# Gate and up products of a SwiGLU group multiplied side by side, in alternating PSUM banks

### What is the reference?

```python
def swiglu(h, w_gate, w_up, w_down):
    return (jax.nn.silu(h @ w_gate) * (h @ w_up)) @ w_down

def reference(x, ln_gains, ffn_w_gate, ffn_w_up, ffn_w_down, ...):
    for i in range(DEPTH):
        h = rmsnorm(x, ln_gains[i, 0])
        x = x + 0.5 * swiglu(h, ffn_w_gate[i, 0], ffn_w_up[i, 0], ffn_w_down[i, 0])
        ...
        h = rmsnorm(x, ln_gains[i, 2])
        x = x + 0.5 * swiglu(h, ffn_w_gate[i, 1], ffn_w_up[i, 1], ffn_w_down[i, 1])
    return rmsnorm(x, final_gain)
```

### What was edited?

For groups 1 to 10 of each FFN, the gate and the up product are computed by one routine. It goes through the same blocks (k, m), and in each it issues every one of the three matmuls first for the gate tile's bank and then for the up tile's bank. TensorE waits for both weight tiles and for both banks before the first of them, and reports both tiles as used after the last. Group 0 is as before.

```diff
@@ -388,6 +388,25 @@
                                       xg_hi[:, k, :], xg_lo[:, k, :], start=(k == 0 and m == 0), stop=(k == DC - 1))
                 last.then_inc(tile_used, 1)
 
+            def both_products(tiles, b):
+
+                his = [col_tile(w_hi, n) for n in tiles]
+                los = [col_tile(w_lo, n) for n in tiles]
+                for k in range(DC):
+                    for m in range(GM):
+                        cols = slice(m * P, (m + 1) * P)
+                        accs = [acc_bank(b + s)[:, m, :] for s in range(2)]
+                        for s in range(2):
+                            nc.tensor.matmul(accs[s], his[s][:, k, cols], xg_hi[:, k, :],
+                                             start=(k == 0 and m == 0), stop=False, skip_group_check=True)
+                        for s in range(2):
+                            nc.tensor.matmul(accs[s], his[s][:, k, cols], xg_lo[:, k, :], start=False, stop=False,
+                                             skip_group_check=True)
+                        for s in range(2):
+                            last = nc.tensor.matmul(accs[s], los[s][:, k, cols], xg_hi[:, k, :], start=False,
+                                                    stop=(k == DC - 1), skip_group_check=True)
+                last.then_inc(tile_used, 2)
+
             def row_product(n, src_hi, src_lo, first=False, final=False, halfway=None):
 
                 hi, lo = row_tile(w_hi, n), row_tile(w_lo, n)
@@ -412,12 +431,19 @@
                         weights(n, i)
                     if g0 + j >= 2:
                         pe.wait_ge(gate_scaled, g0 + j - 1 + 2 * i)
-                    column_product(n, b, norm if static else None)
-                    n = n0 + up_tile(j)
-                    weights(n, i)
+                    if static:
+                        column_product(n, b, norm)
+                        n = n0 + up_tile(j)
+                        weights(n, i)
+                        if g0 + j >= 2:
+                            pe.wait_ge(up_scaled, g0 + j - 1 + 2 * i)
+                        column_product(n, b + 1, stats_norm=norm)
+                        return
+                    un = n0 + up_tile(j)
+                    weights(un, i)
                     if g0 + j >= 2:
                         pe.wait_ge(up_scaled, g0 + j - 1 + 2 * i)
-                    column_product(n, b + 1, stats_norm=norm if static else None)
+                    both_products((n, un), b)
 
                 def down(j, i=0, first=False, final=False):
                     n = n0 + down_tile(j)
```

### What did one profiled run look like?

How to read it: one execution, slowest core, us unless ns; L and a number is a source line. 1 busy time by engine, 2 the same in 40 slices (tenths; PEclk the granted TensorE clock), 3 DMA queues, 4 the chain that set the end, 5 groups by cost and what they waited for, 6 DMA issues and landing times.

```text
span 914.7 us, 17376 instructions
## 1 busy us (share of the span) xinstructions
PE 896.7 (98%) x7431; PEld 887.6 (97%) x7431; DVE 563.5 (62%) x591; ACT 413.3 (45%) x439; POOL 30.4 (3%) x49
## 2 busy tenths in 40 slices
PE   6999999999999999999999999999999999999996
PEld 6999999999998899999999999999999999999996
DVE  6965545649877597455554985545646976456444
ACT  6653433345554565334332663433425664334323
POOL 1650000000000000000000000000000000000000
PEclk9999999999999999999999999999999999999998
DMA  7775555535534247645644476555552475645601
GB/s 264 233 241 183 177 190 182 172 106 184 185 139 140 92 147 268 218 153 181 207 160 138 141 244 215 183 184 183 175 192 93 131 247 179 218 151 179 220 9 47
DMA packets 119112, 158.96 MB, mean 174 GB/s; under 512 B 2528, under 2 KB 106016, under 8 KB 119072
## 3 DMA queue, kind: packets, MB, share of 16 engines
q1 hardware_dynamic: 118976, 158.34, 52.8%
q10 hardware_dynamic: 96, 0.03, 0.0%
HBM read 157.32 MB, written 1.05 MB: 173 GB/s over the span
## 4 chain that ended last, share of the span: by engine, by line
PE 95%; DVE 2%; ACT 1%; DMA 0%; issue 0%; ACTq 0%; DVEq 0%
PE psum L358 30%; PE psum L359 30%; PE psum L360 30%; PE psum L477 1%; PE psum L475 1%; PE psum L479 1%; PE psum L533 1%; PE psum L519 1%; PE psum L508 1%; DVE w_lo L797 1%; DMA gains_rows<-in_final_gain_dram 0%; ACT w_hi L643 0%; ACT scratch L779 0%; PE psum L368 0%; ACT soft L662 0%; PE psum L366 0%
## 5 line engine op out<-in xcount | busy, mean ns | idle before, releaser
L358 PE MATMUL psum<-xg_hi,w_hi 128*128 128x256 f32 x1536 | 436.9, 284 | 0.9 <-DVE w_lo L830 0.6
L359 PE MATMUL psum<-xg_lo,w_hi 128*128 128x256 f32 x1536 | 435.4, 283 | 0.0
L360 PE MATMUL psum<-xg_hi,w_lo 128*128 128x256 f32 x1536 | 435.3, 283 | 0.0
L797 DVE TENSOR_TENSOR w_lo<-raw,w_hi 128x2048 fp32r<-128x2048 f32 x148 | 338.6, 2289 | 28.4 <-ACT w_hi L643 28.3
L358 PEld LDWEIGHTS psum<-xg_hi,w_hi 128*128 128x128 f32 x1536 | 295.5, 192 | 3.4 <-issue 2.7
L359 PEld LDWEIGHTS psum<-xg_lo,w_hi 128*128 128x128 f32 x1536 | 295.6, 192 | 0.0
L360 PEld LDWEIGHTS psum<-xg_hi,w_lo 128*128 128x128 f32 x1536 | 295.5, 192 | 0.0
L643 ACT ACTIVATE w_hi<-raw 128x2048 fp32r<-128x2048 f32 x148 | 277.9, 1903 | 17.3 <-DMA raw<-in_ffn_w_down_dram 8.0
L359 PE MATMUL psum<-h_lo,w_hi 128*128 128x256 f32 x704 | 199.2, 283 | 0.0
L360 PE MATMUL psum<-h_hi,w_lo 128*128 128x256 f32 x704 | 198.9, 282 | 0.0
L358 PE MATMUL psum<-h_hi,w_hi 128*128 128x256 f32 x704 | 197.3, 280 | 0.0
(11 more groups left out here) (96 smaller groups left out, 493.0 us busy)
## 6 DMA issues: line engine op xcount, KB each, us to landing
raw<-in_ffn_w_up_dram SPq DMA_DIRECT2D x44, 1024.0 KB, 5.4
raw<-in_ffn_w_down_dram SPq DMA_DIRECT2D x44, 1024.0 KB, 4.9
raw<-in_ffn_w_gate_dram SPq DMA_DIRECT2D x43, 1024.0 KB, 5.4
raw<-in_attn_w_qkv_dram SPq DMA_DIRECT2D x12, 1024.0 KB, 5.1
raw<-in_attn_w_o_dram SPq DMA_DIRECT2D x4, 1024.0 KB, 4.8
band<-in_x_dram SPq DMA_DIRECT2D x2, 512.0 KB, 4.9
raw<-in_ffn_w_gate_dram SPq DMA_DIRECT2D x4, 256.0 KB, 6.5
raw<-in_pool_w_dram SPq DMA_DIRECT2D x1, 1024.0 KB, 5.6
```

The lines of the kernel that those rows point to most:

```text
L358: nc.tensor.matmul(out, hi, rhi, start=start, stop=False, skip_group_check=True)
L359: nc.tensor.matmul(out, hi, rlo, start=False, stop=False, skip_group_check=True)
L360: return nc.tensor.matmul(out, lo, rhi, start=False, stop=stop, skip_group_check=True)
L797: nc.vector.tensor_tensor(w_lo[:, n % SPL, :], raw[:, n % RAW, :], w_hi[:, n % SPL, :].bitcast(f32), ALU.subtract).then_inc(lo_split, 1)
```

### How fast was the old version?

| what | value |
|---|---|
| time, median of 3 runs (lowest to highest) | 916.85 us (916.48 to 918.16) |
| profiled execution, first to last instruction | 914.7 us |
| mean granted TensorE clock | 0.997 |
| busy: PE / PEld / DVE / ACT / POOL | 98% / 97% / 62% / 45% / 3% |
| DMA | 158.96 MB, mean 174 GB/s, q1 at 52.8% of 16 engines |

### What was predicted before the run?

The prediction took the kernel to be bound by TensorE, with 95% of the chain that ended last on PE. It added 6.4 us of waits, and 0 for bank changes, to 916.85: 923.2 us, range 921.0 to 926.0.

### What happened to the run time?

Change in run time: +1.1%.

The changed kernel takes 927.8 us (median of 4 runs, 925.4 to 928.9) against 917.5 us for the kernel before (4 runs too, one more than in the table above): 10.3 us slower, ratio 1.0108, 95% interval 1.0089 to 1.0127.

A forecast was written before the change was run, and what follows sets the result against it.

The forecast's parts named there:

- Alternating banks are worth nothing: In the 40 reordered gate and up pairs, changing banks at every matmul gains nothing: put at 0.
- The rival by which strict alternation saves 13 ns a matmul: Over the 3840 reordered matmuls, 13 ns spared on each: 50 us less, 873 us with the stalls; faster given 0.08.
- Four stands of 1.6 us: At group 1 of each FFN, TensorE waits 1.6 us for the up tile's split: 4 x 1.6 = 6.4 us.
- The later scaling stays hidden: VectorE scales the gate product some 5.75 us later in each pair, but h is needed later still: no cost.

### Why was the prediction right in its mechanism and too small in its size?

The main cause: each pair needs the up tile's split 48 matmuls earlier, and at the start of group 1 of every FFN that split is not done. TensorE, busy through the whole span, stands for 2.50 us in the first FFN and 1.85 us in each of the other three, and with the slow restart this costs 8.3 us of the 10.3. Only making that early wait, with the products one after the other as before, gave 927.5 us; all pairs but those of the four groups 1 gave 918.6 us; all pairs with the split put ahead of the mean gave 917.9 us; the kernel before took 918.1 us beside them.

The kernel before already showed that its first FFN differs from the others. Timeline of PE before, the first matmul of group 1 there, and of DVE, with the mean and the split of group 1's up tile:

```profile
25.79 0.28 PE L358 MATMUL psum<-xg_hi,w_hi 128*128 128x256 f32 x1
...
21.58 2.29 DVE L797 TENSOR_TENSOR w_lo<-raw,w_hi 128x2048 fp32r<-128x2048 f32 x1
23.78 0.42 DVE L863 TENSOR_SCALAR mean<-psum 128x258 f32<-128x258 f32 x1
...
25.92 2.23 DVE L797 TENSOR_TENSOR w_lo<-raw,w_hi 128x2048 fp32r<-128x2048 f32 x1
```

- **Alternating banks are worth nothing: right.** The prediction put the gain at 0, read from single changes of bank, which could not show what 3840 matmuls in turn do. In steady state (350 to 500 us) matmuls start 119.95 ns apart before and after. The rival by which strict alternation saves 13 ns a matmul, 50 us in all, is refuted.
- **Four stands of 1.6 us: right in kind, mis-sized.** The step that failed is "the boundary is the same in all four FFNs: 4 x 1.6 = 6.4 us". In the first FFN of the kernel before, group 1 begins at 25.79 and the split ends at 28.15, so 2.36 us could have been read there. VectorE is later there because it is in the long split of 21.58 us when TensorE ends the statistics, at 22.97 us. In the other three the 1.6 us left out the time from the split's end to the first matmul (0.26 us) and the slow second start (0.07 us). Measured: 8.3 us.
- **The later scaling stays hidden: right in the groups, wrong once.** VectorE scales the gate product only after both products, and the prediction put this at nothing, since the chain of 3.5 us that follows has 5.75 us after the last group. No group waits for it. But behind the last group of the third FFN VectorE's chain ends 0.5 us later beside TensorE's stream, two splits (4.49 us) follow it, and the pooling mixer, which starts right after, waits for `xg_lo`: 0.53 us. The same 0.5 us is in both traces that keep pairs and lose the stands (group 1 one product after the other, the split ahead of the mean), and is absent where the wait alone is early and the products stay one after the other.
- **The clock: put at nothing, by not being in the sum.** Behind the 2.35 us stand of the first FFN the profiled run has matmuls of 213 ns instead of 120, which cost 1.48 us. The pooling mixer's own wait of 2.2 us, which the kernel before has too, was followed by another such stretch, 1.57 us. A trace with the wait alone early and one with the split ahead of the mean have the second stretch and not the first. Neither comes in every execution: the four runs after took 925.4, 926.9, 928.7 and 928.9 us at mean clocks of 0.997, 0.996, 0.994 and 0.993. The run at 0.997 is 8.2 to 8.7 us above the seven runs of before at 0.997 or 0.998 that were timed beside the experiments (916.7 to 917.2 us), close to 8.3 + 0.5 us. The other twelve runs of before took 918.1 to 918.4 us at 0.995 or 0.996, more by the size of one stretch, so the kernel before seems to have one in many executions too (no trace of such a run was kept). The rest of the 10.3 us has the size of one stretch more; how often the new stand brings one is not settled by four runs.

The sum by what was measured is 8.3 + 0.5 us plus some 1.5 us of half clock; the forecast of 6.4 us held the main term alone and that one 1.9 us short, and so 927.8 us lay above the range that ended at 926.0. With 8.3 in place of 6.4 the same sum gives 916.85 + 8.3 = 925.2 us, inside the range: it is the two terms put at nothing, and the kernel before's median of 917.5 in place of 916.85, that carried the time out of it.

### What carries over to other kernels?

Running two products side by side moves the need for the second one's operands to the start of the first; look at the places where the operands are just in time (here a stage's first group, behind a norm), not at the steady state, where there was slack. Before weighing a gain from changing banks, read the pitch (start to start of neighbouring matmuls) at a place where the stream already changes banks; a rate that only strict alternation would show needs a run. When one producer feeds several boundaries, read each boundary's own rows: the first was 0.7 us worse than the one taken as the pattern.

### What did the hardware show beyond what was expected?

Stands of about the same length had different ends. In the changed kernel's trace the wait of 2.23 us in the pooling mixer was followed by half clock; timeline of PE after:

```profile
718.41 0.77 PE L617 MATMUL psum<-band,scratch 128*128 128x129 f32 x2 [2.23 <-ACT scratch L794]
718.97 0.63 PE L619 MATMUL psum<-band,scratch 128*128 128x128 f32 x2
719.40 0.64 PE L617 MATMUL psum<-band,scratch 128*128 128x129 f32 x2
```

In the kernel before, the same wait of 2.24 us was not; timeline of PE before:

```profile
709.95 0.46 PE L591 MATMUL psum<-band,scratch 128*128 128x129 f32 x2 [2.24 <-ACT scratch L768]
710.25 0.39 PE L593 MATMUL psum<-band,scratch 128*128 128x128 f32 x2
710.47 0.39 PE L591 MATMUL psum<-band,scratch 128*128 128x129 f32 x2
```

Four matmuls take 0.99 us (718.41 to 719.40) in the one and 0.52 us (709.95 to 710.47) in the other. The same wait of 2.2 us was followed by a fall in the traces with the wait alone early and with the split ahead of the mean, and not in the one with group 1 one product after the other. What decides it is open. None of the stands with 1.69 us idle was followed by a fall in these traces. Over 718.3 to 721.6 us in the changed kernel's trace the granted clock is 0.50, over 350 to 500 us it is 1.00. The Trainium skill, "TensorE: Matmul & The Clock Gate", Part 1, names two levels, 1.2 and 2.4 GHz. The granted clock of these stretches agrees.

The pitch of 120 ns for 256 columns, 13 ns over the 107 ns at 2.4 GHz, did not change with the bank, nor with whether two matmuls in a row have the same weights (as the first two of three do before, and none do in the pairs after). The same page of the Trainium skill, section "Back-to-back issue gap", says that in a stream of weight loads and matmuls the spacing is set by both; it gives 2.5 ns over the columns for an isolated matmul, an estimate of 109 ns here, which the trace does not show. That the weight loads make the difference was not tried.
